# Moving the sum of two scan states to GpSimd, and the product behind it to a later place on VectorE

## The edit

GpSimd gets a new function that adds the two directions' states in place for heads 0 to 6, called one head late among its weight loads. VectorE no longer adds for these heads, and its product waits for GpSimd's sum and stands behind the mixing, ahead of the next head's convolution. In the last turn, which has no mixing at this place, the product of head 6 stands behind the first `dve_w`. Head 7 stays as it was.

```diff
@@ pool_program
             for h in range(7):
+                if h >= 1:
+                    pool_sum(e, h - 1)
                 e.wait_ge(p_gb, 2 * h + 2)
                 load_slice(e, 1, 4096 + (h + 1) * 128, d_rgb)
...
+            pool_sum(e, 6)
             for tg in range(16):
...
+        def pool_sum(e, h):
+            s = 2 * h + 1
+            e.wait_ge(v_h, 2 * s + 2)
+            e.tensor_tensor(out=tis[s % 4][:, XO:XO + T], in0=tis[(s - 1) % 4][:, XO:XO + T],
+                            in1=tis[s % 4][:, XO:XO + T], op=ALU.add).then_inc(g_sum)
@@ dve_y
-            e.wait_ge(v_hs, h + 1 + c0 // 1024)
+            if h < 7:
+                e.wait_ge(g_sum, h + 1)
+            else:
+                e.wait_ge(v_hs, 1 + c0 // 1024)
             e.wait_ge(a_ga, 2 * h + 2)
@@ dve_program
                     dve_scan(e, s - 2)
                     dve_scan(e, s - 1)
-                    dve_sum(e, h - 1)
-                    dve_y(e, h - 1)
                 dve_w(e, s)
                 if h < 7:
                     dve_w(e, s + 1)
+                if h < 7:
                     dve_gg(e, h, 0)
                     dve_mix(e, h, 0)
                     dve_fin(e, h, 0)
                     dve_gg(e, h, 1)
                     dve_mix(e, h, 1)
                     dve_fin(e, h, 1)
+                if h >= 1:
+                    dve_y(e, h - 1)
+                if h < 7:
                     dve_conv(e, h + 1, 0)
                     dve_conv(e, h + 1, 1)
                     dve_conv(e, h + 1, 2)
```

More of the change, by code:

```diff
@@ L144, in build_nc @@
         d_out = [sem("d_out%d" % i) for i in range(4)]
-        g_idz, g_ident, g_ones, g_negh, g_pad, g_rstd, g_vrs, g_ors = [sem(n) for n in (
-            "g_idz", "g_ident", "g_ones", "g_negh", "g_pad", "g_rstd", "g_vrs", "g_ors")]
+        g_idz, g_ident, g_ones, g_negh, g_pad, g_rstd, g_vrs, g_ors, g_sum = [sem(n) for n in (
+            "g_idz", "g_ident", "g_ones", "g_negh", "g_pad", "g_rstd", "g_vrs", "g_ors", "g_sum")]
         a_cs, a_e1, a_sp, a_ssq, a_xm, a_gv, a_tap, a_gb, a_u, a_ga, a_gate, a_a, a_a2, a_sq, a_osq = [sem(n) for n in (
```

## The program it belongs to

```python
xc_x = short_conv(xa_x, conv_w, conv_b)                     # width 4, per channel
hf, _, _ = rglru_direction(xc, h0f, wa[0], ..., False)       # r, i = sigmoid(xc @ w + b)
hb, _, _ = rglru_direction(xc, h0b, wa[1], ..., True)        # a = exp(c*r); u = sqrt(1-a^2)*i*xc; h = a*h + u
y_l = hf + hb                                                # the sum of the change
y_s = chunk_sgu(gelu(u_x), gelu(v_x), ...)                   # mixing inside chunks of 128 positions
y = concat([y_l * silu(ga_x), y_s * silu(gb_x)])             # y_l * silu(ga): the product of the change
out = rmsnorm(x + g_x * (y @ w_out))
```

## The kernel as it stood

| | |
|---|---|
| median of 3 runs (lowest, highest) | 610.71 us (610.51, 611.15) |
| the profiled execution's own time, its span on the slowest core | 611.25 us, 609.7 us |
| TensorE, VectorE, ScalarE, GpSimd busy, share of the span | 81%, 79%, 64%, 11% |
| the same between 245 and 290 us (45 us of the head loop), busy us | 37.46, 42.73, 38.92, 4.25 |
| granted TensorE clock between 245 and 290 us | 0.92 |

### Its profile

One profiled execution on the slowest core, in us unless ns is written; L12 is line 12 of the kernel. 1 busy time (PEld: TensorE's weight loads), 2 busy tenths in 40 slices (PEclk: granted clock), 3 DMA queues, 4 the chain that ended last, 5 costly groups with the idle time before them and its releaser, 6 DMA issues.

```text
span 609.7 us, 7573 instructions; the slowest of 8 cores (606.0 to 609.7 us)
## 1 busy us (share of the span) xinstructions
PE 494.1 (81%) x2498; PEld 238.3 (39%) x2498; DVE 483.7 (79%) x461; ACT 387.7 (64%) x385; POOL 69.7 (11%) x105
## 2 busy tenths in 40 slices
PE   0146879999897897897897897888878699999993
PEld 0133546544352352352342343343433244444441
DVE  2342898975369999999999999999999897775554
ACT  2125675534987987987987997897896960222111
POOL 0003333211110111110110100110100000111001
PEclk9996899999997997997997997997998999999997
DMA  7999998003423336831338731421400465564422
GB/s 191 342 337 312 221 228 134 1 1 58 40 19 34 51 40 80 142 35 17 61 36 88 128 35 17 67 29 18 69 1 1 129 226 198 192 230 165 168 110 103
DMA packets 55254, 66.37 MB, mean 109 GB/s; under 512 B 40304, under 2 KB 40304, under 8 KB 55152
## 3 DMA queue, kind: packets, MB, share of 16 engines
q1 hardware_dynamic: 15408, 49.89, 24.1%
q0 software_dynamic: 39808, 15.99, 24.0%
HBM read 69.81 MB, written 14.16 MB: 138 GB/s over the span
## 4 chain that ended last, share of the span: by engine, by line
PE 40%; DVE 18%; issue 18%; ACT 15%; DMA 7%; SPq 1%; DVEq 0%; ACTq 0%; POOLq 0%; POOL 0%
PE ps L891 18%; PE ps L825 8%; PE ps L846 6%; DMA adaW<-w_in 4%; ACT a L421 4%; DVE xc L549 4%; DVE ti L562 3%; DVE ti L582 3%; PE ps L876 3%; DMA adaW<-ada_w 3%; PE ps L904 2%; ACT tr L411 2%; DVE ti L568 2%; ACT tr L429 2%; DVE ti L588 2%
## 5 line engine op out<-in xcount | busy, mean ns | idle before, releaser
L846 PE MATMUL ps<-xmT,wr 128*128 128x512 bf16 x768 | 184.4, 395 | 6.8 <-ACT tr L411 6.7
L846 PEld LDWEIGHTS ps<-xmT,wr 128*128 128x128 bf16 x768 | 76.6, 100 | 105.3 <-issue 24.2
L876 PE MATMUL ps<-xcb,wg 128*128 128x512 bf16 (+1 forms) x160 | 47.6, 399 | 43.2 <-DVE xcb L556 31.1
L549 DVE SCALAR_TENSOR_TENSOR xc<-ps,par,xc 128x770 f32<-128x770 f32 x72 | 72.7, 1018 | 8.0 <-ACT xc L365 2.5
L835 PE MATMUL ps<-xmT,wr 128*128 128x388 bf16 x384 | 64.9, 327 | 5.4 <-ACT sp L390 5.4
L825 PE MATMUL ps<-W,xmT 128*128 128x512 bf16 x256 | 60.5, 395 | 8.8 <-DVE W L650 5.5
L891 PE MATMUL ps<-W,V 128*128 128x512 bf16 x256 | 61.3, 387 | 4.3 <-ACT sp L390 4.2
L277 POOL DMA_DIRECT2D wr<-w_in x32 | 28.3, 886 | 255.0 <-PE ps L846 201.7
L411 ACT ACTIVATE ti<-ps,der 128x1024 f32<-128x1024 f32 (+1 forms) x48 | 41.4, 901 | 23.8 <-PE ps L876 23.7
L835 PEld LDWEIGHTS ps<-xmT,wr 128*128 128x128 bf16 x384 | 36.8, 97 | 31.8 <-issue 6.6
L891 PE MATMUL ps<-ti,xmT 128*128 128x512 bf16 x192 | 46.7, 379 | 0.0
(11 more groups left out here) (89 smaller groups left out, 666.3 us busy)
## 6 DMA issues: line engine op xcount, KB each, us to landing
xin<-x SPq DMA_DIRECT2D x16, 512.0 KB, 11.2
wr<-w_in POOLq DMA_DIRECT2D x32, 256.0 KB, 4.5
out<-tr SPq DMA_DIRECT2D x16, 512.0 KB, 3.1
adaW<-ada_w SPq DMA_DIRECT2D x4, 1024.0 KB, 11.9
V<-ada_w SPq DMA_DIRECT2D x4, 1024.0 KB, 20.7
adaW<-w_in SPq DMA_DIRECT2D x4, 1024.0 KB, 21.1
gub<-x SPq DMA_DIRECT2D x8, 512.0 KB, 4.5
a<-x SPq DMA_DIRECT2D x8, 512.0 KB, 4.7
```

Of the source, the lines that this page charges most:

```text
L549: e.scalar_tensor_tensor(out=xcp, in0=src[:, :, tp:tp + 385], scalar=par[:, P_CW + h * 4 + tp:P_CW + h * 4 + tp + 1], in1=xcp, op0=ALU.mul ...
L846: m = e.matmul(pslice(c + b * 512, 512), lhsT=wr[:, slot * 1024 + k * 128:slot * 1024 + (k + 1) * 128], rhs=xmT[:, k * XP + o:k * XP + o + ...
L876: m = e.matmul(pslice(c + q0 - c0, q1 - q0), lhsT=wg2[:, wo:wo + 128], rhs=xcb[:, q0:q1], start=True, stop=True)
```

## A guess before measuring

The prediction took ScalarE's path to gelu(u), then VectorE's work up to the next cast, to set the loop's turn: six turns of 2.2 us, 13.3 us, less 1.8, about 11.4 us more, 622 us, between 617 and 627.

## Measured

The edit cost 2.7% of the run time.

The changed kernel took 627.32 us (626.25 to 628.38 in the undisturbed executions) against 610.69 us of the kernel before: 1.027 times as long, 95% interval 1.0258 to 1.0281, 16.6 us slower. On the chip of the experiments, cores of one die often had a lower granted clock than the others, so for each kernel whole executions are quoted only where they were undisturbed, and otherwise the spans of dies whose four cores all kept a clock of 0.93 or more.

A forecast was written before the change was run, and what follows sets the result against it.

The forecast's parts named there:

- VectorE arrives at the mixing early and must wait: nothing is gained.: Head loop, before the mixing: relieved of sum and product, VectorE arrives some 4.7 us early and waits; no gain.
- The product costs 2.2 us behind that point; six turns, less 1.8 us of waits, 11.4 us.: Head loop, behind the mixing: the product delays convolution and cast, 6 x 2.2 = 13.3 us, less 1.8, about 11.4 more.
- In the last turn the product of head 6 waits for GpSimd, but VectorE would then wait for ScalarE's root anyway: about zero.: Last turn: head 6's product waits for GpSimd's add, but VectorE would wait for ScalarE's root anyway; about zero.
- GpSimd's add is hidden.: Head loop: GpSimd's add, priced by no row, begins near 340 and has until past 357; taken as hidden.

## Afterwards

### Why the prediction was right in the loop and short by the last turn

The main cause of the 16.6 us is that the change takes time off VectorE where VectorE then has to wait anyway, and adds it where nothing can wait. In a turn of the head loop the mixing can't start before ScalarE ends the first half of gelu(u), some 25 us after the convolution's cast, and from there VectorE works almost without a break to the next cast, which starts the gates of the next head. The product, 2.2 us, now lies on this second stretch: a turn takes 46.0 us where it took 44.2 to 44.5. With the product alone moved, and no add on GpSimd, the kernel took 621.3 us where the kernel before took 611.3 beside it: the loop's whole loss of some 10 us. The other 6 us come from the last turn: with the sum and the product of head 6 alone changed the kernel lost 6.0 us, and with those of head 6 alone put back the change lost only 9.7.

- *VectorE arrives at the mixing early and must wait: nothing is gained.* Right, and measured most plainly with the product alone moved: VectorE waited 2.4 us a turn for gelu(u) in place of next to nothing. In the changed kernel itself the early arrival was mostly gone, for a reason not foreseen: the second `dve_w` of a turn (a gate's product with the convolution's output, ahead of the mixing) took 6.92 us in place of 2.55.
- *The product costs 2.2 us behind that point; six turns, less 1.8 us of waits, 11.4 us.* The mechanism was right, the size a little high: by the profiled core's casts the loop lost 9.6 us, 1.6 us a turn in place of 1.9.
- *In the last turn the product of head 6 waits for GpSimd, but VectorE would then wait for ScalarE's root anyway: about zero.* This step failed: what it put at zero measured 6.0 us, with head 6 alone changed. It asked only what VectorE would wait for, not who waits for VectorE. VectorE's own next step there, the product with the root, was in fact put off by only 0.4 us against the last cast. But the end of head 6's product releases SyncE's loads of output weights and spilled products. That product waited 4.58 us for GpSimd's add. The weights' loads went out 4.5 us later than the loop alone explains, those of the spilled products behind them 1.7 us later, and these took 13.3 us (the median) to land in place of 11.0. TensorE, which had come to them without a wait before, stood 5.04 us, and its first six matmuls then took 2.72 us in place of 1.46.
- *GpSimd's add is hidden.* Half right. It is hidden in the loop only because the change had left VectorE idle time to lose: the two `dve_w` take 9.4 us beside the add in place of 5.0, which eats all but a rest of the 4.7 us that the front was relieved of. With the product put ahead of the mixing again, the add left on GpSimd, and head 6 as before, the kernel was 10.2 us slower than before. So either half of the change alone costs the loop some 10 us, and both together no more: undoing one of them would not have given the loop its time back. The add does not relieve VectorE at all: 2.29 us on VectorE became a delay of 4.4 us. What GpSimd issues behind its adds, the weights of the next head, still came in time: TensorE has no wait for these loads between 200 and 500 us.

That VectorE stands still while GpSimd adds is read from the durations: the second `dve_w` ends 2.4 us after the add (353.74 and 351.31 us in one turn, 307.98 and 305.55 in the one before), and where VectorE has only one `dve_w` to run beside the add, in the last turn, that one takes its 2.54 us. The Trainium skill, "SBUF — State Buffer", section "Who interferes with whom", says that a VectorE instruction with two inputs in SBUF contends with a GpSimd instruction that reads SBUF, over a port pair that is an exclusive lock, and that "Issue order, not op shape, decides who blocks"; the trace agrees, with 6.92 us for a `dve_w` that starts during the add and 2.54 us for the one that starts before it. The runs don't show that it is a port.

### What to carry to other kernels

An engine that is busy 95% of a stretch need not be what sets its length: look for the point in the turn where it meets the other engines (here gelu(u)), and count work moved from before that point to behind it as a loss, however full the engine was before it. When an instruction is moved, list all that its semaphore releases, DMA queues too, in the first and the last turn as well as in the steady one. And before giving VectorE's work to GpSimd, look at what VectorE runs beside it, and count GpSimd's duration as time in which VectorE may stand still, not as time won: here it stood for 4.4 of the add's 6.7 us.

### What the runs showed of the hardware that had not been expected

The fp32 add of 128x2048 took 2.29 us on VectorE and 6.69 to 6.72 us on GpSimd, each time beside a `dve_w` that had begun some 0.24 us before it. From that `dve_w`'s end to the add's end it is 4.4 us (485.40 to 489.82 in the last turn), so the add seems to have waited for VectorE in turn; a run with GpSimd by itself was not made. The Trainium skill, "GPSIMD Engine Reference", section "Elementwise — side-by-side cycle accounting", gives 4497 ns for such an add on GpSimd and 2293 ns on VectorE: the second is this trace's 2.29 us, the first is near the 4.4 us that are left when the shared stretch is taken off.

A blocked VectorE instruction appears in the profile as a long one, with no idle time and no releaser: VectorE's busy time rose from 483.7 to 492.4 us with seven instructions taken away. TensorE, after its 5.04 us without work, had a granted clock of 0.50 from 512.98 to 515.90 us and 0.99 from 515.90 to 520.00, that is 1.2 GHz and then 2.4 GHz nearly throughout, and the first six matmuls took 1.3 us more than the 1.46 us before:

```profile
512.98:515.90 2.92, 2.92 (x7) 1.01 (x8) 2.82 (x2) 0.00 (x0) 0.00 (x0) 0.50 1.05 293
515.90:520.00 4.10, 4.10 (x20) 1.90 (x19) 3.82 (x3) 0.00 (x0) 0.00 (x0) 0.99 1.02 267
```

These are busy times of the engines by stretch (TensorE, its weight loads, VectorE, ScalarE, GpSimd), then the granted clock, the DMA share and GB/s.
